# Moving a shared expert's products out of the routing stretch of a two-layer MoE trunk, and preloading a fifth routed expert in their place

## The chip, the cores and the metric

The kernel runs on one core of one Trainium2 chip. The metric is the device time of one execution in microseconds (us). Before the change the median of three runs is 1306.58 us (1305.34 to 1309.5).

## The reference

The model has two layers on x of 256 tokens by 1024. Layer 0 mixes tokens by differential attention, layer 1 by a gated linear recurrence; each is followed by a layer norm, a mixture of experts and another layer norm. All is float32. The change touches the mixture of experts alone, which is this:

```python
def swiglu(x, w_gate_up, w_down):
    gate, up = jnp.split(x @ w_gate_up, 2, axis=-1)
    return (jax.nn.silu(gate) * up) @ w_down
...
    idx, w = route(xf, w_router, bias)
    y = routed_experts(xf, idx, w, w_gate_up, w_down) + swiglu(xf, ws_gate_up, ws_down)
```

There are 64 routed experts of inner width 256. Every token picks 8 of them; one shared expert of the same size takes all tokens. An expert's gate-up weights are 1024 by 512 (2 MiB) and its down weights 256 by 1024 (1 MiB), so a layer streams 64 times 3 MiB of routed weights once, and 3 MiB of the shared expert.

## The kernel before, in words

It is written engine by engine: one block each for SyncE (SP, which issues all the DMAs), TensorE (PE), ScalarE (ACT) and VectorE (DVE), in an order written out by hand, with a semaphore wait ahead of each use. A wait of SP stands in its stream, so all the DMAs behind it wait as well.

**Slots.** Weights of routed experts live in five slots. Slot 0's gate-up part is one half of the tile `stream` (buffer 0) and its down part the lower half of buffer 1; slots 1 and 2 are in `w_gu` and `w_dn`, slots 3 and 4 in `odd`. `stream` also carries the mixer's weights, in an order fixed by the list `ITEMS` (L105 to L110), which ends each layer with the shared expert's gate-up weights (`sgu`, 2 MiB, buffer 0) and the down weights of the first expert of slot 0 (`dn0`, 1 MiB, buffer 1). The upper half of buffer 1 takes the gain and bias of the second layer norm (`ln_second`, L222).

**Groups and turns.** Experts are worked in groups whose tokens share the 128 rows of TensorE: the first two groups of a layer hold two experts each (`first_groups`, L960), whose weights are loaded before the routing is known (`load_fixed`, L375). Then twelve turns follow, `it` from 0 to 11, each of a group of three experts (`u` = 0, slots 0 to 2) and one of two (`u` = 1, slots 3 and 4): `step`, L1002. For a group TensorE gathers tokens by one-hot products (`gather`, L768), multiplies by gate-up (`gate_up`, L797; in quarters for the very first group, L812), turns the hidden rows (`turn_hidden`, L819), multiplies by down (`down`, L836) and scatters to the sum in four PSUM banks (`scatter`, L847). ScalarE copies from PSUM and takes the silu (all through one helper, L1211), VectorE multiplies, makes one-hots and splits numbers in two parts.

**What releases a load.** Slot s of turn `it` is loaded when the same slot's use in the turn before has ended: gate-up after `gu_ps`, down after `dn_ps` (`load_group`, L424). In turn 0 and turn 1 this is cut finer: quarters and halves (`load_first_turn`, L391; `load_gate_halves`, L436). In `load_first_turn` slot 0's gate-up weights come after the pieces of slots 1 to 4 and after both tiles of the shared gate-up product (`sh_ps`, L415).

**The shared expert.** It has a gate-up product per tile of 128 tokens (`shared_gate_up`, L854, 8 matrix products, each recorded as two). TensorE issues it in pieces while it waits for the routing: one piece behind the first router product, one behind the second transposition of x, seven before `positions` (L887), one behind it, and the last six, of the second tile, in `first_groups` between `turn_hidden` and `down` of the first group. The hidden rows are turned by `turn_shared` (L878), twice in `first_groups`. Its down weights are loaded to x (L525, x being free once it is split in two), and `shared_down` (L929) is issued ahead of turn 2. `residual` (L940) adds the scaled x ahead of turn 4.

**The routing** is a chain between engines: router product, sigmoid (ACT), top-k (DVE, up to `chosen_ok`, L1789), `positions` (PE), table and one-hots (DVE, L1795 and L1753), first gather (PE), sorted table (PE), `order_ok` (DVE, L1817), which SP needs for the addresses of turn 0. `keep_warm(n)` (L577) is n matrix products whose result nobody reads.

## Time and profile before

| | us |
|---|---|
| median of three runs | 1306.58 |
| the profiled execution's own time | 1306.77 |
| its span in the profile | 1304.8 |
| TensorE busy | 1223.7 (94% of the span) |
| VectorE, ScalarE busy | 290.2, 342.3 |
| moved by the DMA queues | 455.13 MB, mean 349 GB/s |

Times in the trace are counted from the span's start. TensorE's busy time counts records whose ends are modelled, and overlapping ones once, so 94% doesn't say that it works at its peak. "GB/s" is what all 16 DMA engines moved. The expert stretch of layer 0 lies between about 160 and 637 us, that of layer 1 between about 815 and 1294 us.

### The profile page before, as it was taken

To read this page: it belongs to the slowest core of one execution; us is meant where nothing else is said; L and a number is where in the kernel's file an instruction comes from. 1 tells how busy PE (TensorE), PEld (TensorE's weight loads), DVE (VectorE), ACT (ScalarE), POOL (GpSimd) and SP (SyncE) were. 2 spreads that over 40 slices of the span, in tenths; PEclk is the share of its full clock that TensorE was granted. 3 is DMA by queue.
4 is the path that set the end of the run, shared out by engine and by line. 5 is a ranking of instruction groups with operands and counts; after the bars stand their busy time and mean duration, and the time that the engine had idled before them with its cause. 6 is when DMAs were issued, how large, how long until landed. Compare 5 with 4: busy or idle time off the path is not lost.

```text
span 1304.8 us, 19268 instructions
## 1 busy us (share of the span) xinstructions
PE 1223.7 (94%) x7421; PEld 618.9 (47%) x7422; DVE 290.2 (22%) x671; ACT 342.3 (26%) x881; POOL 0.2 (0%) x4
## 2 busy tenths in 40 slices
PE   9998999999999888899999999999999998889995
PEld 5454554444444443344478555544444444434442
DVE  1223542101111111110305924411011110111013
ACT  1234323222222122222114532232122222222221
POOL 0000000000000000000000000000000000000000
PEclk9999999999999999999999999999999999999998
DMA  8363679999999999999853347799999999999993
GB/s 292 129 265 122 251 290 390 423 422 424 426 423 424 427 425 425 425 424 420 310 212 130 130 153 280 284 377 422 422 427 425 422 426 427 424 425 424 426 419 157
DMA packets 66211, 455.13 MB, mean 349 GB/s; under 512 B 5984, under 2 KB 6384, under 8 KB 30832
## 3 DMA queue, kind: packets, MB, share of 16 engines
q1 hardware_dynamic: 66160, 454.41, 85.3%
q8 instruction: 37, 0.61, 0.2%
q14 instruction: 14, 0.11, 0.0%
HBM read 453.34 MB, written 1.05 MB: 348 GB/s over the span
## 4 chain that ended last, share of the span: by engine, by line
PE 67%; DMA 26%; DVE 2%; ACT 2%; issue 1%; SPq 1%; DVEq 0%
PE ps L797 21%; DMA odd<-in_moe_w_gate_up 19%; PE ps L590 9%; PE ps L836 8%; PE ps L768 5%; PE ps L601 4%; PE ps L617 4%; DMA w_dn<-in_moe_w_down 4%; PE ps L847 4%; DMA w_gu<-in_moe_w_gate_up 2%; PE ps L858 2%; PE ps L947 1%; DMA stream<-in_hgrn_w_in 1%; PE ps L812 1%; PE ps L936 1%
## 5 line engine op out<-in xcount | busy, mean ns | idle before, releaser
L1211 ACT ACTIVATE work<-ps 128x512 f32<-128x512 f32 (+3 forms) x254 | 120.3, 476 | 604.7 <-PE ps L797 423.1
L797 PE MATMUL ps<-odd,work 128*64 128x512 f32 x832 | 198.1, 628 | 32.0 <-DMA odd<-in_moe_w_gate_up 30.7
L797 PE MATMUL ps<-stream,work 128*32 128x512 f32 x768 | 171.1, 598 | 13.0 <-DMA w_gu<-in_moe_w_gate_up 10.0
L797 PE MATMUL ps<-w_gu,work 128*32 128x512 f32 x768 | 171.2, 598 | 0.0
L590 PE MATMUL ps<-stream,xT 128*128 128x512 f32 x320 | 142.8, 597 | 0.3 <-ACT xT L1211 0.2
L1876 DVE TENSOR_TENSOR y_lo<-ps,y_hi 128x512 fp32r<-128x512 f32 x104 | 71.9, 692 | 301.5 <-ACT y_hi L1211 301.5
L797 PEld LDWEIGHTS ps<-odd,work 128*64 128x64 f32 x832 | 66.3, 144 | 150.6 <-issue 150.6
L1871 DVE SCALAR_TENSOR_TENSOR work<-work,small,ps 128x256 f32<-128x256 f32 x52 | 25.0, 481 | 477.5 <-ACT work L1211 462.9
L768 PE MATMUL ps<-pick,x_hi 128*128 128x256 f32 x416 | 114.2, 307 | 0.0
L768 PEld LDWEIGHTS ps<-pick,x_hi 128*128 128x128 f32 x416 | 78.9, 190 | 58.9 <-issue 58.9
L768 PE MATMUL ps<-pick,x_lo 128*128 128x256 f32 x416 | 103.5, 282 | 0.0
L797 PEld LDWEIGHTS ps<-stream,work 128*32 128x32 f32 x768 | 49.7, 110 | 112.9 <-issue 112.5
L836 PE MATMUL ps<-odd,work 128*64 128x512 f32 x416 | 100.3, 604 | 0.9 <-ACT work L1211 0.9
L1211 ACT ACTIVATE y_hi<-ps 128x512 fp32r<-128x512 f32 x104 | 62.2, 598 | 129.3 <-PE ps L836 129.3
L836 PE MATMUL ps<-w_dn,work 128*32 128x512 f32 (+1 forms) x416 | 94.4, 595 | 0.0
L836 PE MATMUL ps<-stream,work 128*32 128x512 f32 x384 | 87.1, 594 | 7.6 <-ACT work L1211 5.7
L590 PEld LDWEIGHTS ps<-stream,xT 128*128 128x128 f32 x320 | 58.9, 190 | 68.1 <-issue 66.0
L847 PE MATMUL ps<-y_hi,place 128*128 128x512 f32 x208 | 87.6, 421 | 1.2 <-DVE y_lo L1876 1.2
L847 PE MATMUL ps<-y_lo,place 128*128 128x512 f32 x208 | 82.3, 396 | 0.0
L768 PEld LDWEIGHTS ps<-pick,x_lo 128*128 128x128 f32 x416 | 79.0, 190 | 0.4 <-issue 0.4
L847 PEld LDWEIGHTS ps<-y_hi,place 128*128 128x128 f32 x208 | 39.1, 188 | 49.4 <-issue 35.2
L617 PE MATMUL ps<-stream,odd 128*128 128x512 f32 x128 | 56.3, 594 | 1.2 <-issue 0.8
(223 smaller groups left out, 1061.4 us busy)
## 6 DMA issues: line engine op xcount, KB each, us to landing
w_gu<-in_moe_w_gate_up SPq DMA_DIRECT2D x40, 2048.0 KB, 23.0
odd<-in_moe_w_gate_up SPq DMA_DIRECT2D x40, 2048.0 KB, 24.2
w_dn<-in_moe_w_down SPq DMA_DIRECT2D x52, 1024.0 KB, 25.0
odd<-in_moe_w_down SPq DMA_DIRECT2D x48, 1024.0 KB, 21.8
stream<-in_moe_w_gate_up SPq DMA_DIRECT2D x20, 2048.0 KB, 17.4
stream<-in_moe_w_down SPq DMA_DIRECT2D x24, 1024.0 KB, 23.7
odd<-in_moe_w_gate_up SPq DMA_DIRECT2D x24, 1024.0 KB, 17.1
w_gu<-in_moe_w_gate_up SPq DMA_DIRECT2D x16, 1024.0 KB, 16.3
```

Of the source, the lines that this page charges most:

```text
L590: t = pe.matmul(ps[:, unit_bank(n), :], xT[:, j, tt * P:(tt + 1) * P], w[:, j, :], start=(j == 0), stop=(j == J - 1))
L601: t = pe.matmul(ps[:, n % 4, i * SEQ:(i + 1) * SEQ], w[:, j, c:c + P], xT[:, j, :], start=(j == 0), stop=(j == J - 1))
L617: t = pe.matmul(ps[:, tt * HALVES + c, :], oT[:, h, tt * P:(tt + 1) * P], w[:, h, :], start=(h == 0), stop=(h == HEADS - 1))
L768: t = pe.matmul(ps[:, bank, i * 2 * P:(i + 1) * 2 * P].rearrange("p (u c) -> p u c", u=2), half[:, tt, j, :], pick[:, :, tt, :], start=(n ...
L797: t = pe.matmul(ps[a:b, bank, :], xg[:, u, j, a:b], gate_up_of(s)[:, j * BANK:(j + 1) * BANK], start=(j == 0), stop=(j == J - 1))
L812: t = pe.matmul(ps[a:a + SLOTS, 5, :], xg[:, 0, j, a:a + SLOTS], gate_up_of(s)[:, j * BANK:(j + 1) * BANK], start=(j == 0), stop=(j == J - 1))
L836: t = pe.matmul(ps[a:b, 5 + 2 * half, :], hidT[:, u, f, a:b], down_of(s)[:, at:at + BANK], start=(f == 0), stop=(f == FT - 1))
L847: t = pe.matmul(ps[:, tt * HALVES + half, :], place[:, u, tt * P:(tt + 1) * P], y[:, half, :], start=first and y is y_hi, stop=last and y ...
L858: t = pe.matmul(ps[:, SHARED_BANK[tt], :], xT[:, j, tt * P:(tt + 1) * P], w[:, j * BANK:(j + 1) * BANK], start=(j == 0), stop=(j == J - 1))
L1211: return nc.scalar.activation(out_, in_, func, **kw)
L1871: stt(out=hid[:, u, :], in0=silu[:, u, :], scalar=gate_slot[:, u:u + 1], in1=ps[:, bank, FF:2 * FF], op0=ALU.mult, op1=ALU.mult).then_inc( ...
L1876: tt_op(y_lo[:, half, :], ps[:, 5 + 2 * half, :], y_hi[:, half, :].bitcast(F32), ALU.subtract).then_inc(ylo_ok, 1)
```

## The change

The shared expert's gate-up product is taken out of the routing stretch. Tile 0 runs as a whole ahead of turn `it` = 5, tile 1 ahead of `it` = 7, both in PSUM bank 7; `turn_shared` stands between the two halves of `down` in those turns; `shared_down` runs ahead of `it` = 9, and `residual` ahead of `it` = 3. Where the product's pieces stood, `keep_warm` is issued: 3 products in place of the piece behind the second transposition, 16 ahead of `positions`, 3 behind it; nothing stands in for the piece behind the first router product, nor for the six in `first_groups`. `turn_hidden` of the first group comes ahead of `turn_list` and `turn_pick` there.

The loads follow. Buffer 0 of `stream` takes the gate-up weights of slot 0's first expert (`gu0`) where it took the shared ones. The shared gate-up weights are loaded as two halves of 1 MiB: one to the upper half of buffer 1 where `ln_second` was loaded, one to x where the shared down weights were. The shared down weights go to `xT` and are issued, with `ln_second`, between the two groups of turn 8. Slot 0's load and the wait for `sh_ps` leave `load_first_turn`.

The loops over turns are split: on TensorE, turns 5 and 7 stand outside of loops, and loops hold turn 2, turns 3 and 4, turn 6, turn 8, turns 9 and 10. ScalarE and VectorE are split alike.

```diff
...
 GROUPS = 2 + 2 * TURNS
-SHARED_AT, RESIDUAL_AT = 2, 4
+RESIDUAL_AT, SHARED_AT, SHARED_DOWN_AT = 3, (5, 7), 9
...
-    ITEMS += [("sgu", _layer, 0), ("dn0", _layer, 0)]
+    ITEMS += [("gu0", _layer, 0), ("dn0", _layer, 0)]
...
         sh_act, sh_hidden = part(work, 4992, FF), part(work, 5248, FF)
-        sh_down = x.rearrange("p a d -> p (a d)")
+        sh_down = xT.rearrange("p j t -> p (j t)")
+        sh_gate_up = [x.rearrange("p a d -> p (a d)"), stream[:, 1, DN:2 * DN]]
         silu, hid, hidT = part(work, 2048, 2, FF), part(work, 2560, 2, FF), part(work, 3072, 2, FT, P)
...
             def load_ln(dst, layer, c, arrived):
                 for i, v in enumerate((ln_gain, ln_bias)):
                     sp.dma_start(dst[:, i * D:(i + 1) * D], v[layer, c:c + 1, :].broadcast_to([P, D])).then_inc(arrived, 16)
+
+            def load_shared_gate_up(layer, part_):
+                w = shared_w_gate_up[layer].rearrange("(p j) n -> p (j n)", j=J)
+                sp.dma_start(sh_gate_up[part_], w[:, part_ * GU // 2:(part_ + 1) * GU // 2]).then_inc(sgu_in, 16)

             def load_fixed(layer, p, gates, downs):
...
                         piece(s, i, 2)
-                sp.wait_ge(sh_ps, TT * (layer + 1))
-                piece(0, 0, 1)
...
                 load_item(k)
-                load_ln(ln_second, layer, 1, ln2_in)
+                load_shared_gate_up(layer, 1)
                 k += 1
                 sp.wait_ge(x_ready, 4 * layer + 2)
                 load_fixed(layer, 1, (), (1,))
                 sp.wait_ge(xT_ps, 2 * (2 * layer + 2))
                 sp.wait_ge(x_split, TT * (layer + 1))
-                sp.dma_start(sh_down, shared_w_down[layer].rearrange("(p j) n -> p (j n)", j=FT)).then_inc(sdn_in, 16)
+                load_shared_gate_up(layer, 0)
                 load_first_turn(layer)
                 load_second_turn(layer)
-                with sp.Fori(2, TURNS - 1) as it:
+                with sp.Fori(2, SHARED_AT[1] + 1) as it:
+                    for u in range(2):
+                        load_group(layer, it, u)
+                load_group(layer, SHARED_AT[1] + 1, 0)
+                sp.wait_ge(sh_ps, TT * (layer + 1))
+                sp.dma_start(sh_down, shared_w_down[layer].rearrange("(p j) n -> p (j n)", j=FT)).then_inc(sdn_in, 16)
+                load_ln(ln_second, layer, 1, ln2_in)
+                load_group(layer, SHARED_AT[1] + 1, 1)
+                with sp.Fori(SHARED_AT[1] + 2, TURNS - 1) as it:
                     for u in range(2):
                         load_group(layer, it, u)
                 load_last_turn(layer)
...
+                def shared_gate_up(tt):
+
+                    pe.wait_ge(sgu_in, 32 * (layer + 1))
+                    pe.wait_ge(ylo_ok, 2 * (base + 2 + 2 * SHARED_AT[tt]))
+                    for j in range(J):
+                        w = sh_gate_up[2 * j // J]
+                        at = j % (J // 2) * BANK
+                        t = pe.matmul(ps[:, 7, :], xT[:, j, tt * P:(tt + 1) * P], w[:, at:at + BANK],
                                       start=(j == 0), stop=(j == J - 1))
-                    if js[-1] == J - 1:
-                        t.then_inc(sh_ps, 1)
+                    t.then_inc(sh_ps, 1)

                 pe.wait_ge(router_in, 16 * (layer + 1))
                 for tt in range(TT):
                     turn_x(2 * layer + 1, tt)
-                    if tt == 0:
-                        keep_warm(4)
-                    else:
-                        shared_gate_up(0, range(1, 2))
+                    keep_warm((4, 3)[tt])
                     xT_wait(2 * layer + 1, tt)
                     for j in range(J):
                         t = pe.matmul(ps[:, 4, tt * NE:(tt + 1) * NE], xT[:, j, tt * P:(tt + 1) * P], w_router[:, j, :],
                                       start=(j == 0), stop=(j == J - 1))
-                    if tt == 0:
-                        shared_gate_up(0, range(0, 1))
...
                     sort_table()
-                    pe.wait_ge(sh_hid, TT * layer + 1)
                     gate_up_quarter(g, 0, gates)
-                    turn_shared(0)
                     gather(g, 2, bank=7)
                     gate_up_quarter(g, 1, gates)
                     gather(g, 3, bank=1)
                     pe.wait_ge(gates_ok, layer + 1)
                     turn_pick(g, 0, ((0, 2), True))
                     gate_up(g + 1, 1, (3, 4), gates, halves=True, bank=7)
+                    turn_hidden(g, 0)
                     turn_list()
                     turn_pick(g + 1, 1, ((2, 2), False))
-                    pe.wait_ge(shT_ev, TT * layer + 1)
-                    turn_hidden(g, 0)
-                    shared_gate_up(1, range(2, J))
                     down(g, 0, 0, (1, 2), downs)
                     pe.wait_ge(hid_ok, g + 2)
                     down(g, 0, 1, (1, 2), downs)
-                    turn_shared(1)
                     gather(g + 2, 0)
                     pe.wait_ge(ovf_ok, layer + 1)
                     for half in range(HALVES):
                         scatter(g, 0, half, first=True)
-                    pe.wait_ge(shT_ev, TT * (layer + 1))
                     turn_hidden(g + 1, 1)
...

-                def step(it, u, halves=False, rest=0, last=False):
...
                     down(g, u, 0, slots, downs)
+                    if shared is not None:
+                        turn_shared(shared)
                     if ahead:
                         gather(g + 1, 2)
...

-                shared_gate_up(0, range(2, J))
-                shared_gate_up(1, range(0, 1))
+                keep_warm(16)
                 positions()
-                shared_gate_up(1, range(1, 2))
+                keep_warm(3)
                 pe.wait_ge(x_split, TT * (layer + 1))
                 base = layer * GROUPS

                     step(0, u, halves=True)
                 for u in range(2):
                     step(1, u, rest=16 * (2 * layer + 1))
+                steps(2, RESIDUAL_AT)
+                residual()
+                steps(RESIDUAL_AT, SHARED_AT[0])
+                for tt, it in enumerate(SHARED_AT):
+                    shared_gate_up(tt)
+                    step(it, 0, shared=tt)
+                    step(it, 1)
+                    steps(it + 1, (SHARED_AT[1], SHARED_DOWN_AT)[tt])
                 shared_down()
-                steps(SHARED_AT, RESIDUAL_AT)
-                residual()
-                steps(RESIDUAL_AT, TURNS - 1)
+                steps(SHARED_DOWN_AT, TURNS - 1)
                 step(TURNS - 1, 0, rest=16 * (2 * layer + 2))
...
                         act.wait_ge(sh_hid, TT * layer + tt)
-                    f(sh_act, ps[:, SHARED_BANK[tt], 0:FF], ACT.Silu).then_inc(sh_silu, 1)
+                    f(sh_act, ps[:, 7, 0:FF], ACT.Silu).then_inc(sh_silu, 1)

...
                     gathered(g, 1, bank=2)
-                    shared_turned(0)
                     gathered(g, 2, bank=7)
...
                     for half in range(HALVES):
                         high_part(g, half)
-                    shared_turned(1)
                     gathered(g + 2, 0)
                     hidden_turned(g + 1, 1)
...

-                def step(it, u, last=False):
+                def step(it, u, shared=None, last=False):
                     g = it * 2 + (base + 2 + u)
                     ahead = u == 1 and not last
+                    if shared is not None:
+                        shared_silu(shared)
                     gate_silu(g, u)
...
                         high_part(g, half)
+                        if half == 0 and shared is not None:
+                            shared_turned(shared)
                         if ahead:
...
-                shared_silu(0)
+                def steps(a, b):
+                    with act.Fori(a, b) as it:
+                        for u in range(2):
+                            step(it, u)
+
                 first_groups()
-                with act.Fori(0, TURNS - 1) as it:
-                    for u in range(2):
-                        step(it, u)
+                steps(0, SHARED_AT[0])
+                for tt, it in enumerate(SHARED_AT):
+                    step(it, 0, shared=tt)
+                    step(it, 1)
+                    steps(it + 1, (SHARED_AT[1], TURNS - 1)[tt])
...
                 tt_op(table[:, :, 1, :], score, chosen, ALU.mult)
-                shared(layer, 0)
                 dve.wait_ge(pos_ps, layer + 1)
...
                     hidden(base + 1, 1, bank=7)
-                    shared(layer, 1)
                     one_hot(base + 2, FIXED, 0, columns_of(2), slot)
...
-                def step(it, u, last=False):
+                def step(it, u, tile=None, last=False):
                     g = it * 2 + (base + 2 + u)
+                    if tile is not None:
+                        shared(layer, tile)
                     if u == 1 and not last:
...
```

## Rows read from the trace of the kernel before

**Rows 1.** The page: busy us and instructions by engine; the chain's shares by engine.

```profile
PE 1223.7 (94%) x7421; PEld 618.9 (47%) x7422; DVE 290.2 (22%) x671; ACT 342.3 (26%) x881; POOL 0.2 (0%) x4
...
PE 67%; DMA 26%; DVE 2%; ACT 2%; issue 1%; SPq 1%; DVEq 0%
```

**Rows 2.** Stretches: us; engines' busy us (records); PE clock; DMA share, GB/s.

```profile
170.00:182.00 12.00, 12.00 (x70) 7.03 (x70) 6.97 (x30) 3.04 (x6) 0.00 (x0) 1.00 0.41 131
182.00:206.00 24.00, 24.00 (x114) 11.42 (x112) 3.78 (x10) 6.07 (x20) 0.00 (x0) 1.00 1.01 395
206.00:224.00 18.00, 17.85 (x134) 7.93 (x134) 1.86 (x3) 5.89 (x19) 0.00 (x0) 1.00 0.93 361
224.00:588.00 364.00, 338.60 (x2098) 158.65 (x2090) 46.76 (x95) 87.60 (x242) 0.00 (x0) 0.98 1.01 425
...
878.00:1282.00 404.00, 378.26 (x2330) 176.76 (x2322) 50.49 (x101) 96.26 (x266) 0.00 (x0) 0.98 1.01 423
422.90:459.88 36.98, 33.18 (x204) 15.86 (x205) 4.46 (x9) 8.64 (x24) 0.00 (x0) 0.95 1.01 425
```

**Rows 3.** The chain in order of time, layer 0: start us, us, what.

```profile
213.10 7.00 PE ps L797 x64
...
244.59 7.00 PE ps L797 x64
...
412.68 27.22 DMA odd<-in_moe_w_gate_up
440.04 8.80 PE ps L797 x32
```

**Rows 4.** Timeline of SP, layer 0: start us, us, DMAs issued, merged by line.

```profile
177.28 7.85 SPq L399 DMA_DIRECT2D w_gu<-in_moe_w_gate_up  x8
188.67 4.04 SPq L399 DMA_DIRECT2D odd<-in_moe_w_gate_up  x4
197.80 0.34 SPq L399 DMA_DIRECT2D stream<-in_moe_w_gate_up  x1
201.53 0.85 SPq L419 DMA_DIRECT2D w_dn<-in_moe_w_down  x2
210.83 0.85 SPq L422 DMA_DIRECT2D odd<-in_moe_w_down  x2
216.88 0.34 SPq L446 DMA_DIRECT2D stream<-in_moe_w_gate_up  x1
```

**Rows 5.** Timeline of TensorE, ScalarE and VectorE, routing and first groups of layer 0.

```profile
153.58 1.16 PE L577 MATMUL ps<-place 128*128 128x512 f32 x4
...
162.12 6.23 PE L858 MATMUL ps<-stream,xT 128*128 128x512 f32 x14
...
166.73 0.29 DVE L1789 TENSOR_TENSOR work<-work 128x128 f32<-128x128 f32 x1
...
168.18 0.33 PE L892 MATMUL ps<-work,cst 128*128 128x64 f32 x2
...
175.89 0.51 PE L884 MATMUL ps<-cst,work 128*128 128x128 f32 x2
...
192.45 5.32 PE L858 MATMUL ps<-stream,xT 128*128 128x512 f32 x12
...
193.34 0.38 ACT L1211 ACTIVATE work<-ps 128x256 f32<-128x256 f32 x1
...
197.70 3.65 PE L836 MATMUL ps<-w_dn,work 128*64 128x512 f32 x16
```

**Rows 6.** The page: instruction queue (packets, MB, share); a DMA group, us to landing.

```profile
q8 instruction: 37, 0.61, 0.2%
...
odd<-in_moe_w_gate_up SPq DMA_DIRECT2D x40, 2048.0 KB, 24.2
```

**Rows 7.** TensorE groups at 400:412 and 584:596: busy, mean ns | idle before.

```profile
L797 PE MATMUL ps<-odd,work 128*64 128x512 f32 x32 | 8.8, 712 | 1.9 <-DMA odd<-in_moe_w_gate_up 1.9
...
L797 PE MATMUL ps<-odd,work 128*64 128x512 f32 x32 | 7.1, 594 | 1.8 <-DMA odd<-in_moe_w_gate_up 1.8
```

More of the change, by code:

```diff
@@ L113 @@
 HGRN_COLUMNS = [2048, 1024, 1536, 0, 512, 2560, 3072, 3584]
-SHARED_BANK = [5, 3]
 TURN_BANK = [4, 5, 4, 5, 0, 1, 2, 3]
 def arrived(k):
-    return 16 * sum(ITEMS[i][0] != "dn0" for i in range(k % 2, k + 1, 2))
+    return 16 * sum(ITEMS[i][0] not in ("gu0", "dn0") for i in range(k % 2, k + 1, 2))
 def unit_bank(n):
@@ L314, in build_trunk @@
         dn_ps, yhi_ok, ylo_ok, moe_ps = sem("dn_ps"), sem("yhi_ok"), sem("ylo_ok"), sem("moe_ps")
-        sdn_in, zeros_ok = sem("sdn_in"), sem("zeros_ok")
+        sgu_in, sdn_in, zeros_ok = sem("sgu_in"), sem("sdn_in"), sem("zeros_ok")
         load_ps, dup_ok = sem("load_ps"), sem("dup_ok")
@@ L345, in last_use @@
             return {"in": (proj_ps, 12 * layer + 2 * c + 2), "out": (outp_ps, 4 * layer + c + 3),
-                    "sgu": (gu_ps, GROUPS * layer + GROUPS - 1), "dn0": (dn_ps, 2 * GROUPS * layer + 2 * GROUPS - 2)}[name]
+                    "gu0": (gu_ps, GROUPS * layer + GROUPS - 1), "dn0": (dn_ps, 2 * GROUPS * layer + 2 * GROUPS - 2)}[name]
         @block.sync
@@ L364, in load_item @@
                     src = w[0].rearrange("(h p) n -> p h n", p=P)[:, :, c * BANK:(c + 1) * BANK]
-                elif name == "sgu":
-                    dst, src = buf, shared_w_gate_up[layer].rearrange("(p j) n -> p (j n)", j=J)
+                elif name == "gu0":
+                    dst, src = buf, expert_gu(layer, FIXED)
                 else:
                     dst, src = buf[:, 0:DN], expert_dn(layer, FIXED)
-                sp.dma_start(dst, src).then_inc(dn_in[0] if name == "dn0" else stream_in[k % 2], 16)
+                sp.dma_start(dst, src).then_inc({"gu0": gu_in[0], "dn0": dn_in[0]}.get(name, stream_in[k % 2]), 16)
             def load_ln(dst, layer, c, arrived):
@@ L852, in experts @@
             def experts(layer):
-                def shared_gate_up(tt, js):
-                    w = item("sgu", layer, 0)
-                    for j in js:
-                        t = pe.matmul(ps[:, SHARED_BANK[tt], :], xT[:, j, tt * P:(tt + 1) * P], w[:, j * BANK:(j + 1) * BANK],
+                def shared_gate_up(tt):
[5 more added lines that the diff above has]
+                        t = pe.matmul(ps[:, 7, :], xT[:, j, tt * P:(tt + 1) * P], w[:, at:at + BANK],
                                       start=(j == 0), stop=(j == J - 1))
-                    if js[-1] == J - 1:
-                        t.then_inc(sh_ps, 1)
+                    t.then_inc(sh_ps, 1)
                 pe.wait_ge(router_in, 16 * (layer + 1))
@@ L1000, in first_groups, with step @@
                     turn_pick(g + 2, 0, ((FIXED, 3), False))
-                def step(it, u, halves=False, rest=0, last=False):
+                def step(it, u, halves=False, rest=0, shared=None, last=False):
                     g = it * 2 + (base + 2 + u)
@@ L1855, in shared @@
                     dve.wait_ge(shT_ps, TT * layer + tt)
-                tt_op(sh_hidden, sh_act, ps[:, SHARED_BANK[tt], FF:2 * FF], ALU.mult).then_inc(sh_hid, 1)
+                tt_op(sh_hidden, sh_act, ps[:, 7, FF:2 * FF], ALU.mult).then_inc(sh_hid, 1)
             def experts(layer):
@@ L1901, in experts, with steps @@
                 first_groups()
-                with dve.Fori(0, TURNS - 1) as it:
-                    for u in range(2):
-                        step(it, u)
+                def steps(a, b):
+                    with dve.Fori(a, b) as it:
+                        for u in range(2):
+                            step(it, u)
+                steps(0, SHARED_AT[0])
+                for tt, it in enumerate(SHARED_AT):
+                    step(it, 0, tile=tt)
+                    step(it, 1)
+                    steps(it + 1, (SHARED_AT[1], TURNS - 1)[tt])
                 step(TURNS - 1, 0)
```

1 line of the change is left out of this document (removed).

## The prediction, made before the changed kernel ran

> **What bounds the kernel now.** I read the chain that ended last first [rows 1]: 67% TensorE, 26% DMA. The reader should not take that for "two thirds TensorE-bound", since a chain only says who released whom. So I went to the stretches [rows 2]. From 224 to 588 us the DMA engines move 425 GB/s with a share of 1.01, from 878 to 1282 us 423 GB/s: they are full for all but the start of both expert stretches, also where the chain runs over TensorE. The chain in order of time [rows 3] shows the two paces. An early turn takes TensorE 244.59 - 213.10 = 31.5 us; a later one takes 36.98 us, from 422.90 to 459.88 [rows 2], with TensorE waiting for weights. A turn brings 5 times 3 MiB; 1 MiB is 1.049 MB, at 425 GB/s 2.47 us, so 15 MiB take 37.0 us: the later pace is that of the DMA. A load of slots 3 and 4 lands 24.2 us after its issue [rows 6], and the pair's own 4 MiB are 9.9 us of that, so some 14 us of work is queued ahead of it. Roughly that much TensorE can be late before a DMA engine idles.
>
> So the end of an expert stretch is: the moment from which the queues stay full, plus the bytes still to come, plus a tail that the change leaves alone. In layer 0 that moment is the first load of turn 1, issued at 216.88 [rows 4]. Check: eleven turns and the next item of 2 MiB are 167 MiB, 412 us, which gives 629; the queues are full in the rows up to 588 and the stretch ends at about 637, the last group's work included. What counts is what the change does to that moment and to the bytes behind it.
>
> **What it takes out.** (a) Ahead of `positions`: the seven products run from 162.12, but `chosen_ok` comes at 166.73 + 0.29 = 167.02 and `positions` starts at 168.18 [rows 5]. Sixteen keep-warm products, at (1.16 - 0.4) / 3 = 0.25 us each [rows 5], end near 166.5, so `positions` starts at about 167.1: 1.1 us earlier, and with it the first gather, the sorted table, `order_ok` and SP's first pieces. (b) The first `turn_shared`: 0.27 us between its start at 175.89 and the next gather. (c) The six products of the second tile, 192.45 to 197.70: 5.25 us. They hide something. After the change `turn_hidden` comes 0.34 us earlier than `turn_pick`'s end, so ScalarE's copy of the hidden rows, which ran at 193.34 for 0.38 us behind `placed` [rows 5], runs at 193.68 to 194.06 (old clock), and `down` starts at 194.1 instead of 197.70: 3.6 us won, 1.6 us of new idle time. (d) The second `turn_shared`, 0.25 us. Sum: 1.1 + 0.27 + 3.6 + 0.25 = 5.2 us by the start of turn 0. In layer 1 the same rows repeat, with `positions` 0.9 us earlier by the same view there: 5.0 us. Bounds: 4.0 (half of the new idle time again) to 6.8 (no idle time at all).
>
> **What that does to the DMA.** I follow the queue by issue times; the latency is the same before and after. Before: the eight quarter pieces, the last issued at 185.13, are done by 187.6; the halves of slots 3 and 4 (188.67 and about 192.4) keep it busy to 198.5, slot 0's 2 MiB (197.80) to 203.5, the downs of slots 1 and 2 (201.53) to 208.4; idle to 210.83; 2 MiB to 215.8; idle to 216.88. That is 3.5 us of idle time; the row of 206 to 224 us has 361 of 425 GB/s, which is 2.7 us. After: the pieces 1.1 to 1.4 us earlier, the halves to 197.1, no load of slot 0, the downs (196.3) to 202.0, idle to 205.6, to 210.5, idle to 211.7. The queues are full from 211.7 instead of 216.88: 5.2 us earlier.
>
> But nothing was taken from the bytes. Preloaded before: shared gate-up 2, `dn0` 1, `ln_second` 1, shared down 1 MiB. After: `gu0` 2, `dn0` 1, shared gate-up 2. Five and five. `ln_second` and the shared down weights, 2 MiB, now travel in turn 8, where the queues are full, while the 2 MiB of slot 0 travelled before at 197.80, where they were going to have idle time. Price: 2 times 2.47 = 4.93 us. Layer 0: 4.93 - 5.2 = -0.3 us. Layer 1: 4.93 - 5.0 = -0.1 us. By the bounds of the shift each layer lies between -1.9 and +0.9 us.
>
> A page speaks against the change here: the Trainium skill, DMA: Bandwidth & Descriptors, section Where 436 GB/s comes from, says that loads from HBM are held by the memory's side at some 358 GB/s per core. The moved 2 MiB would then cost 5.86 us, and the sum would be 1.9 us higher over both layers. The 425 GB/s held for 364 us [rows 2] disagree with it, and the sum goes by the row.
>
> **What it adds in the turns.** Each tile of the shared product is 16 records at (168.18 - 162.12) / 14 = 0.43 us, 6.9 us, before turns 5 and 7; `shared_down`, also 16 records, moves from turn 2 to turn 9, `residual` from 4 to 3. TensorE has 37.0 - 31.5 = 5.5 us to spare per turn there. Turn 5 overruns by 6.9 + 0.5 - 5.5 = 1.9 us, turn 7 by 1.4, turn 9 not at all, since 4.9 us of DMA were put in front of it. The cover is the 14 us of queued work; I cost this at nothing. SP's new wait on `sh_ps` stands behind turn 8's first group, whose own wait on `dn_ps` comes after tile 1, so it holds nothing up. The silu, product and copy per tile on ScalarE and VectorE (under 0.5 us each) run beside the 7 us gate-up product.
>
> **Program size.** A turn is 204 + 205 TensorE records [rows 2]. Written out or as a loop body, a layer had 5 turns and has 10 now, so 10 more turns of code are fetched. Instructions brought were 0.61 MB for 0.2% of the span, 2.6 us, or 4.3 us per MB [rows 6]; the static TensorE records before were 7421 + 7422 [rows 1] less 14 repeated turns of 409, 9,100, so at most 67 B each, and the added 4,090 are 0.27 MB. At 2.35 (the rate of the data) to 4.3 us per MB: 0.6 to 1.2 us, nearly all while the queues are full. I take 1.0, as instructions' own row is the nearer one; the low end is nothing, if fetching slips in.
>
> **Sum** against the profiled execution, 1306.77: -0.3 - 0.1 + 1.0 = 1307.4. The median of the runs is 0.2 lower, 1306.58, so 1307.2 is forecast: no change. This kernel's measurement tells about 0.3% (3.9 us) from nothing.
>
> **Rivals.** (1) *Faster: the 5 us pass through.* If the end followed TensorE, or if the moved 2 MiB fell into idle time, both layers would gain their shift: 1306.6 - 10.2 + 1.0 = 1297.4. For it: the 67% of the chain [rows 1]. Against it: 425 GB/s since 224 us [rows 2]. 7%. (2) *Slower: the clock.* New idle time of some 0.9 us behind the first router product, 0.6 us before `positions` and 1.6 us before `down`, with light matrix products between. After 1.9 us of idle time a gate-up product took 8.8 us, after 1.8 us 7.1 [rows 7]; so a drop from 2.4 to 1.2 GHz costs at least 1.7 us, and it decides if it falls ahead of 211.7 in both layers, where nothing covers it: +3.4 with one drop each, up to +7 with two: 1310.6 to 1314. The Trainium skill, TensorE: Matmul & The Clock Gate, section What's actually happening, has the clock held down by default and released by activity, which by itself favours this rival; the two rows say that gaps of this size fall on either side. 10%. (3) *Slower: late tiles.* If the cover were not there, the overruns would show: 3.3 us per layer, 1313.8. Against it: 24.2 us to landing. 4%. (4) *The preload does nothing by itself*: slot 0's weights were on time before (turn 0 starts behind `scatter`, not behind a DMA), so if program size also costs nothing, 1306.2. Inside the forecast's case, 15% of it.
>
> **Chances.** Forecast with (4): 79%; its own range is 1303 to 1310.5 (shift bounds -3.8 and +1.8, program 0 to 1.2, spread of the medians about 1.5), of which I leave 7% below 1302.7. So faster 0.14, same 0.72, slower 0.14. The range 1302 to 1311.5 leaves out rival 1, half of 2 and 3, and some 5% of tails.
>
> **What would show it.** Right: `positions` about 1 us after the end of the keep-warm products' 4 us; `down` of the first group behind a wait for ScalarE of about 1.6 us; the first load of turn 1 issued near 211.7; no slot 0 load among turn 0's; 425 GB/s without a dip from about 219 to 588, turns 5, 7 and 9 included; waits for DMA starting one or two turns earlier; the end of layer 0 within 2 us of before. Wrong: a stretch with less than 415 GB/s inside turns 5 to 9 (rival 3), a clock under 1.00 between 158 and 212 (rival 2), or an end of layer 0 that is 5 us earlier (rival 1).

## The result, and the profile after

The changed kernel takes 1313.05 us (median of 7 runs, 1310.1 to 1313.28) against 1306.76 (1305.34 to 1309.5, 7 runs) before: ratio 1.0041, 95% interval 1.0028 to 1.0053. It is **slower by 0.4%**; "no change" was forecast, at 1307.2 with a range up to 1311.5. The profiled execution took 1313.08 us, span 1311.3, 6.3 more than the one shown before.

The page after: busy us and instructions of TensorE; the chain's shares; the instruction queue.

```profile
PE 1236.5 (94%) x7465; PEld 622.4 (47%) x7466; DVE 290.5 (22%) x671; ACT 342.9 (26%) x881; POOL 0.2 (0%) x4
...
q8 instruction: 54, 0.88, 0.3%
...
PE 68%; DMA 24%; DVE 3%; ACT 2%; issue 1%; SPq 1%; DVEq 0%
```

The shares hardly move, so they tell nothing of the cause. The stretches do (us; engines' busy us and records; clock; DMA share; GB/s), the last three being parts of turns 5, 7 and 9, which now hold the shared tiles and the shared down pass:

```profile
170.00:182.00 12.00, 12.00 (x67) 8.23 (x66) 7.52 (x31) 2.07 (x4) 0.00 (x0) 0.86 0.37 134
...
206.00:224.00 18.00, 17.85 (x138) 7.77 (x137) 2.56 (x4) 5.84 (x20) 0.00 (x0) 1.00 0.90 347
224.00:588.00 364.00, 347.69 (x2101) 159.66 (x2104) 44.80 (x91) 87.86 (x244) 0.00 (x0) 0.98 1.01 424
878.00:1282.00 404.00, 385.75 (x2354) 177.78 (x2354) 51.23 (x103) 99.17 (x276) 0.00 (x0) 0.98 1.01 424
380.00:412.00 32.00, 31.87 (x186) 13.40 (x187) 3.50 (x8) 6.63 (x22) 0.00 (x0) 1.00 1.01 425
452.00:484.00 32.00, 31.87 (x184) 12.77 (x180) 3.72 (x8) 6.52 (x21) 0.00 (x0) 1.00 1.01 424
532.00:564.00 32.00, 31.68 (x186) 13.24 (x186) 3.98 (x8) 6.23 (x20) 0.00 (x0) 1.00 1.01 422
```

Two things stand there. The DMA engines are as full as in [rows 2], through the three longer turns too: the late work of TensorE is covered. And the first row has a clock of 0.86 where [rows 2] has 1.00. Finer stretches and the timeline of TensorE (start us, us, what, idle time before) show where:

```profile
168.00:170.00 2.00, 1.38 (x13) 1.38 (x13) 1.36 (x8) 0.00 (x0) 0.00 (x0) 1.00 0.97 397
170.00:172.00 2.00, 2.00 (x10) 1.71 (x10) 1.86 (x10) 0.00 (x0) 0.00 (x0) 0.59 1.04 430
172.00:174.00 2.00, 2.00 (x12) 2.00 (x12) 0.49 (x3) 0.54 (x2) 0.00 (x0) 0.56 0.32 131
174.00:176.00 2.00, 2.00 (x17) 1.56 (x17) 0.00 (x0) 0.93 (x3) 0.00 (x0) 1.00 0.03 8
```

```profile
161.85 1.97 PE L881 MATMUL ps<-w_router,xT 128*128 128x64 f32 x16 [0.92 <-ACT xT L1219]
163.63 3.92 PE L587 MATMUL ps<-place 128*128 128x512 f32 x16
168.62 0.43 PE L899 MATMUL ps<-work,cst 128*128 128x64 f32 x2 [1.08 <-DVE work L1804]
...
170.21 1.51 PE L587 MATMUL ps<-place 128*128 128x512 f32 x3
...
195.90 3.65 PE L846 MATMUL ps<-w_dn,work 128*64 128x512 f32 x16 [1.54 <-ACT work L1219]
```

The keep-warm products end at 167.55. After 1.08 us of idle time come five groups of narrow products, and at 170.2 TensorE runs at about half speed, 1.2 GHz instead of 2.4, for most of 4 us: three keep-warm products take 1.51 us, where the same three take 0.94 at full clock. The gap before `down` is 1.54 us, as worked out (1.6), and costs nothing here. In layer 1 of the same trace the clock falls twice, and elsewhere: among the keep-warm products ahead of `positions`, and behind the gap before `down`. The rows of layer 1 (columns as above):

```profile
822.00:826.00 4.00, 4.00 (x12) 3.13 (x12) 3.20 (x30) 0.28 (x1) 0.00 (x0) 0.57 1.02 430
852.00:856.00 4.00, 3.15 (x8) 0.93 (x10) 1.22 (x4) 0.75 (x3) 0.00 (x0) 0.63 1.01 424
```

What SP issues after in layer 0 is then (start us, us, DMAs):

```profile
199.74 0.85 SPq L421 DMA_DIRECT2D w_dn<-in_moe_w_down  x2
208.80 0.85 SPq L424 DMA_DIRECT2D odd<-in_moe_w_down  x2
214.84 0.34 SPq L448 DMA_DIRECT2D stream<-in_moe_w_gate_up  x1
```

No load of slot 0 is left. Everything up to attention's end differs by chance between two traces (below), so I count from the start of the second router product: 160.30 us before (154.94 + 5.36 from the trace), 161.85 after. The first load of turn 1 comes 56.58 us behind it in [rows 4] and 52.99 us here: 3.6 us earlier, not 5.2.

The last difference is in layer 1's mixer. The chain in order of time, around it:

```profile
759.05 3.63 PE ps L600 x8
762.68 1.19 PE ps L1163 x80
763.88 1.56 issue
765.44 0.26 PE ps L1163 x4
```

Between two of 84 small products TensorE stands for 1.56 us, and neither a semaphore nor a DMA released it. I read it as waiting for instructions; the trace doesn't name what it waited for. The trace before has no such row there. Instructions come in 54 packets, 37 before.

### The profile page after: what moved, and what is told of

Same layout as the page of the kernel before. It is cut to its first block, busy times and chain, and to the rows that moved or that the text cites. A ratio compares the mean times of both kernels' runs of the same rounds, so it can differ in the third digit from the quotient of the medians.

```text
span 1311.3 us, 19002 instructions
## 1 busy us (share of the span) xinstructions
PE 1236.5 (94%) x7465; PEld 622.4 (47%) x7466; DVE 290.5 (22%) x671; ACT 342.9 (26%) x881; POOL 0.2 (0%) x4
## 4 chain that ended last, share of the span: by engine, by line
PE 68%; DMA 24%; DVE 3%; ACT 2%; issue 1%; SPq 1%; DVEq 0%
PE ps L807 21%; DMA odd<-in_moe_w_gate_up 21%; PE ps L600 9%; PE ps L846 9%; PE ps L778 5%; PE ps L627 4%; PE ps L611 4%; PE ps L857 4%; PE ps L871 2%; DMA w_dn<-in_moe_w_down 2%; PE ps L954 1%; DMA stream<-in_hgrn_w_in 1%; PE ps L822 1%; PE ps L943 1%; ACT work L1219 1%
## 5 line engine op out<-in xcount | busy, mean ns | idle before, releaser
L1219 ACT ACTIVATE work<-ps 128x256 f32<-128x256 f32 (+3 forms) x254 | 120.5, 477 | 607.4 <-PE ps L807 408.3
L807 PE MATMUL ps<-odd,work 128*64 128x512 f32 x832 | 193.9, 620 | 29.7 <-DMA odd<-in_moe_w_gate_up 29.4
L846 PE MATMUL ps<-odd,work 128*64 128x512 f32 x416 | 100.3, 604 | 0.9 <-ACT work L1219 0.9
L807 PEld LDWEIGHTS ps<-stream,work 128*32 128x32 f32 x768 | 45.9, 110 | 106.9 <-issue 106.5
## 6 DMA issues: line engine op xcount, KB each, us to landing
stream<-in_moe_w_down SPq DMA_DIRECT2D x24, 1024.0 KB, 20.7
```

Of the source, the lines that this page charges most:

```text
L807: t = pe.matmul(ps[a:b, bank, :], xg[:, u, j, a:b], gate_up_of(s)[:, j * BANK:(j + 1) * BANK], start=(j == 0), stop=(j == J - 1))
L846: t = pe.matmul(ps[a:b, 5 + 2 * half, :], hidT[:, u, f, a:b], down_of(s)[:, at:at + BANK], start=(f == 0), stop=(f == FT - 1))
L1219: return nc.scalar.activation(out_, in_, func, **kw)
```

## Experiments

Each ratio is against runs of the kernel before on the same chip, whose medians were 1306.39 us (beside a1, w1, w2, g1), 1305.85 (b2, w3, p1, d1) and 1305.97 (b6, p2, g2, g3). The table reads each trace in the same way: start of turn 0 after the second router product, in both layers; from that product to the end of the last down pass ("experts"); from the end of layer 0's last down pass to layer 1's second router product ("mixer"), and, under "instr.", TensorE's stops of over 0.1 us among those small products that nothing in the trace released.

| kernel | ratio | turn 0 | experts, layers 0 and 1 | mixer | instr. |
|---|---|---|---|---|---|
| before | 1 | +52.73, +52.73 | 474.43, 476.60 | 180.39 | 0 |
| b2 before again | - | +52.74, +52.71 | 474.92, 476.89 | 183.63 | 0 |
| g1 before, all loops split | 1.0024 | +52.74, +52.71 | 474.08, 476.13 | 180.73 | 0 |
| g2 TensorE's loop split | 1.0021 | +52.71, +52.72 | 474.37, 474.39 | 182.42 | 0.39 |
| g3 the others' split | 1.0006 | +52.71, +52.72 | 475.35, 473.14 | 181.45 | 0.25 |
| b6 turn 0 early | 0.9981 | +49.27, +48.80 | 472.87, 472.67 | 181.59 | 0.75 |
| after | 1.0041 | +49.15, +49.53 | 475.80, 478.06 | 182.46 | 1.56 |
| a1 changed again | 1.0036 | +49.48, +49.15 | 476.98, 476.41 | 182.32 | 1.34 |
| w1 first gaps filled | 1.0032 | +49.27, +49.28 | 475.62, 475.87 | 182.57 | 1.58 |
| w2 wider filler | 1.0058 | +48.75, +48.73 | 475.59, 477.52 | 184.87 | 2.62 |
| w3 all gaps filled | 1.0020 | +47.59, +47.59 | 474.19, 474.62 | 183.41 | 2.55 |
| p1 w3, code moved by 128 | 1.0020 | +47.60, +47.61 | 475.05, 475.16 | 183.32 | 1.72 |
| p2 w3, code moved by 911 | 1.0027 | +47.60, +47.61 | 475.01, 474.75 | 183.97 | 2.42 |
| d1 no shared down load | 0.9997 | +49.54, +48.16 | 473.80, 472.20 | 182.73 | 1.40 |

By the table the 6.5 us between the spans of before and after are 1.55 ahead of the second router product, 1.37 and 1.46 in the experts' stretches and 2.07 in the mixer.

**The controls.** a1 is the changed kernel, b2 the kernel before, both without an edit.

> The changed kernel once more, to see what of its 6.5 us longer span repeats. Theory A (all of it belongs to the change: a lower clock while the routing of each layer runs, some 1.6 us per layer in the expert stretches, and a stall of TensorE for instructions of 1.6 us in layer 1's mixer): the same three events stand in this trace, and the time is again 6 us over before. Rival B (part of it is chance, above all the 1.66 us which one attention product of 8 steps took longer in layer 0, 5.26 against 3.60 us, in code that the change leaves alone): that event is absent here, or falls elsewhere, while the two expert stretches repeat.

> The kernel before once more, for a second trace. The first router product started at 154.94 us there and at 155.97 to 157.33 in five kernels with the same code ahead of it. Theory (chance: the clock falls or not in the attention's last products): here it starts anywhere from 155 to 157.5. Rival (something of the other programs delays the attention): 154.9 again. In both, from layer 0's last down product to layer 1's second router product it is 180.4 again, without a stall of TensorE for instructions, and from a layer's second router product to its last down product 474 to 477 us.

a1: 1311.71 us, 1.0036 (1.0023 to 1.0049). The clock falls in both layers again, but not at the same places: in layer 0 twice (0.61 in 164 to 168 us, 0.57 in 194 to 198), in layer 1 once, at the first gather (0.57 in 829 to 833). The mixer stalls for 1.34 us. b2's trace was needed for what chance does to unchanged code: the second router product starts 1.3 us later than in the first trace, since in attention, 120 to 132 us, the clock is 0.86 and not 1.00 (0.72 in g1, g2 and b6, 0.86 in the trace after), and the mixer takes 3.2 us more. So 1.5 of the 6.3 us between the two traces shown is not the change.

**The gaps.** w1 fills the gaps ahead of and behind the router products and ahead of `positions`; w3 the one before `down` too. w2 has heavier filler products, of the size and number of the removed ones, in the places ahead of the first gather; it leaves the gap before `down` open.

```diff
 w1, against the changed kernel
-                    keep_warm((4, 3)[tt])
+                    keep_warm((4, 7)[tt])
...
+                    if tt == 0:
+                        keep_warm(3)
...
-                keep_warm(16)
+                keep_warm(20)
 w3, besides: in first_groups, ahead of down(g, 0, 0)
+                    for _ in range(6):
+                        pe.matmul(ps[:, 3, :], x_hi[:, 0, 0, :], x_hi[:, 0, 0:4, :].rearrange("t j p -> t (j p)"), start=True, stop=True)
 w2, in place of w1's
+                    pe.matmul(ps[:, 7, :], ident, cst[:, 0:BANK], start=True, stop=True)
...
-                keep_warm(16)
+                keep_warm_wide(7)
```

> Changed kernel with more keep-warm products where TensorE idles in the routing stretch: 3 behind the first router product (0.65 us of idle time there), 7 instead of 3 behind the second transposition (0.93 us), 20 instead of 16 ahead of the positions (1.07 us). Theory (new idle time lowers the clock, 0.86 in the 12 us from 170, and moves turn 0 by 1.7 us per layer): the clock stays at 1.00 from 158 to 212 us in layer 0 and likewise in layer 1, turn 0 starts 5 us earlier against its router product than before instead of 3.5, each expert stretch is 1.5 us shorter than the changed kernel's, 3 us in all. Rival (the light keep-warm products themselves do not hold the clock, idle time or not): the clock falls here as well and the time stays within 1 us of the changed kernel.

> Changed kernel with float32 products of constants, of the size of the shared expert's, in exactly the places and numbers of the removed ones in the routing stretch (1, 1, 7, 1), their results unread. Theory: the clock stays at 1.00; the positions start as late as before (1.1 us are given back), so turn 0 starts 4.1 us earlier than before against its router product instead of 3.5, and the kernel is some 1 us faster than the changed one. Rival that light products cannot hold the clock: this one keeps it and w1 does not. Rival that the fall of the clock has another cause in the first groups: it falls here too, and the time is 1 us per layer over the changed kernel's.

> w1 with six light products of x_hi, results unread, in the 1.5 us in which TensorE waits ahead of the first group's down product. In w1 the clock fell just there (down took 5.35 us, clock 0.57 from 194 to 198) and in the changed kernel ahead of the first gather or there. Theory (one fall of the clock per layer, 1.7 us, wherever the gap is left; with none left turn 0 starts 5.1 us ahead of before): turn 0 starts 47.6 us after the second router product (before 52.73, changed 49.15 to 49.53), each expert stretch is 1.7 us shorter than the changed kernel's 476.8, so about 475.1, and the kernel some 3 us faster than the changed one: 1308.5 to 1309.5. Rival (the expert stretches do not follow turn 0's start but are bound otherwise): turn 0 is earlier and the time is the changed kernel's.

w1: 1.0032 (1.0015 to 1.0048), no better than a1. Its first quarter starts 1.5 us earlier than in the trace after, but now the clock falls behind the gap before `down`, and the first down pass takes 5.35 us instead of 3.65 (timeline, then the stretches around it):

```profile
194.16 5.35 PE L846 MATMUL ps<-w_dn,work 128*64 128x512 f32 x16 [1.53 <-ACT work L1221]
```

```profile
190.00:194.00 4.00, 2.63 (x18) 1.26 (x14) 0.46 (x3) 1.66 (x7) 0.00 (x0) 1.00 1.03 403
194.00:198.00 4.00, 3.84 (x10) 1.18 (x12) 1.03 (x4) 0.33 (x2) 0.00 (x0) 0.57 1.00 420
```

w2: 1.0058 (1.004 to 1.0077). The clock doesn't fall in either layer, though the gap before `down` is as long as in w1:

```profile
194.95 3.65 PE L851 MATMUL ps<-w_dn,work 128*64 128x512 f32 x16 [1.53 <-ACT work L1226]
```

So the gap alone doesn't bring the fall; whether the heavier filler more than 20 us before it held the clock or chance did, two layers don't tell. The filler gives 1.1 us back ahead of `positions`, and w2's mixer stalls longest, 2.62 us. w3, with no gap left, tells whether the gaps are needed for a fall. The timeline of its TensorE:

```profile
162.00 4.82 PE L587 MATMUL ps<-place 128*128 128x512 f32 x20
167.00 0.43 PE L901 MATMUL ps<-work,cst 128*128 128x64 f32 x2 [0.17 <-DVE work L1808]
...
168.59 0.94 PE L587 MATMUL ps<-place 128*128 128x512 f32 x3
...
191.05 1.64 PE L991 MATMUL ps<-x_hi 128*128 128x512 f32 x6
192.73 3.65 PE L846 MATMUL ps<-w_dn,work 128*64 128x512 f32 x16
```

The clock is 1.00 in every stretch of the routing, turn 0 starts 5.14 us earlier than before in both layers, and 1.56 to 1.94 us earlier than in the trace after. p1 and p2, which have its filler, repeat this to 0.02 us. By medians w3 is 1308.94 us, 1.0020 (1.0006 to 1.0033). Its gain on a1, 0.0016 or 2.1 us, is within what the two intervals leave open; the traces carry this reading. The experts' stretches of w3, p1 and p2 have means of 474.75 and 474.84 us, those of after, a1 and w1 476.13 and 476.78: **the falls of the clock, one or two in a layer, cost 1.4 and 1.9 us**. The five whole traces of before's turns (b6 aside) have means of 474.63 and 475.43. So without the falls the change gives +0.12 and -0.59 us in the experts' stretches, -0.5 in all, where -0.4 was forecast. That they agree to 0.1 us is luck: the five traces of unchanged turns differ among themselves by 1.3 us in layer 0 and 3.75 in layer 1, and w2, without a fall, has 477.52 us in layer 1, of which its turn 0, 1.1 us later than w3's, explains a part.

The start of turn 0 is the sharper measure. Against w3's +47.6 it tells what a fall costs by its place, in the eight layers of after, a1, w1 and d1 (below; its routing is the changed kernel's):

| where the clock falls | seen in | turn 0 later by |
|---|---|---|
| at the first gather | after layer 0, a1 layer 1 | 1.56 us |
| before `down` | w1, both layers | 1.7 us |
| in the keep-warm products and before `down` | after layer 1, a1 and d1 layer 0 | 1.9 us |
| before the second router product | d1 layer 1 | 0.6 us |

A fall among the keep-warm products adds only 0.2 to 0.4 us, as TensorE waits for VectorE behind them in any case.

**The bytes.** d1 leaves out the load of the shared down weights, 1 MiB per layer, and the wait for it; the shared down pass reads what lies there.

```diff
-                sp.dma_start(sh_down, shared_w_down[layer].rearrange("(p j) n -> p (j n)", j=FT)).then_inc(sdn_in, 16)
...
-                    pe.wait_ge(sdn_in, 16 * (layer + 1))
```

> The changed kernel without the load of the shared expert's down weights and its wait (1 MiB per layer left out; the product still runs, on what xT holds). Theory (the queues are full from turn 1 to the last turn, so each MiB moved there costs 2.47 us): 4.9 us faster than the changed kernel, 1307 to 1308, both expert stretches shorter by 2.5 us. Rival (the load in turn 8 is hidden and the loss comes from the products put in turns 5, 7 and 9): within 1 us of the changed kernel.

1306.36 us, 0.9997 (0.9983 to 1.0012): 0.0039 below a1, 5.1 us for 2 MiB, where 2 times 2.47 = 4.9 was worked out. The two intervals leave about 2.5 us either way, so the size is rough, but that the moved bytes are not hidden is clear.

b6 asks the opposite: the kernel before without five of the six products of the second shared tile in `first_groups` (that part of the shared expert's output is left out), so turn 0 comes earlier and no byte is moved.

```diff
-                    shared_gate_up(1, range(2, J))
+                    shared_gate_up(1, range(J - 1, J))
```

> The kernel before, with five of the six products of the second shared tile left out of the first groups (its work is left out, so the shared expert's part of the output is wrong); no load, no loop and no byte is changed. 1.2 us idle before the first down pass may be new. Theory (what counts is the moment from which the queues are full plus the bytes behind it): turn 0 starts 3.2 to 3.6 us earlier in each layer, and as no byte is added the end follows it: ratio 0.9945 to 0.9955 (-6 to -7.2 us) if the clock stays at 2.4 GHz there, 0.997 if it falls once per layer in the new gap. Rival (an earlier turn 0 is swallowed by a later wait of the expert stretch): 0.999 to 1.000, and the stretch from the router to the last down is as long as before.

1304.74 us, 0.9981 (0.9968 to 0.9995): -2.5 us, and -0.7 at least, -4.2 at most. Neither expectation is met, though the interval reaches both the rival's 0.999 and the 0.997 of a fallen clock, and no clock fell: turn 0 is 3.5 and 3.9 us earlier, but the stretches of the experts are 1.8 and 2.8 us shorter than the means of before's traces. Two stretches of 12 us, both from 48 us behind the second router product, before and in b6, tell why:

```profile
208.30:220.30 12.00, 12.00 (x94) 5.16 (x93) 1.38 (x2) 3.28 (x11) 0.00 (x0) 1.00 0.90 337
```

```profile
210.53:222.53 12.00, 11.46 (x97) 4.95 (x99) 0.48 (x1) 3.29 (x15) 0.00 (x0) 1.00 1.01 419
```

Before, 337 of 425 GB/s leave 2.5 us of idle time; in b6 it is used up, and an earlier request finds the queues full. Megabytes moved since the second router product, summed from such stretches in layer 0, give a view that needs no theory:

| us behind it | 42 | 54 | 60 | 100 | 300 | 420 |
|---|---|---|---|---|---|---|
| before | 13.4 | 17.9 | 19.9 | 36.9 | 121.7 | 172.8 |
| b6 | 13.2 | 18.2 | 20.7 | 37.7 | 122.5 | 173.7 |
| w3 | 13.7 | 17.5 | 20.0 | 37.0 | 121.8 | 172.7 |
| after | 13.1 | 17.1 | 19.4 | 36.3 | 121.1 | 171.9 |

b6 is 0.8 MB ahead, 1.9 us at 425 GB/s, from 60 us to the end. w3 has 2 MiB less to load ahead of turn 1 and starts turn 1 5.1 us sooner; it is 0.4 MB behind at 54 us and level with before at 60: the trade of my sum, seen directly. After lies 0.6 MB, 1.4 us, behind at 100 us: the clock.

**The program.** g1 is the kernel before with every engine's turn loop split as in the change; g2 splits TensorE's alone, g3 all but TensorE's.

```diff
 g1 and g2, TensorE
-                steps(SHARED_AT, RESIDUAL_AT)
+                steps(2, 3)
+                steps(3, 4)
...
-                steps(RESIDUAL_AT, TURNS - 1)
+                steps(4, 5)
+                for it in (5, 7):
+                    for u in range(2):
+                        step(it, u)
+                    steps(it + 1, (7, TURNS - 1)[it == 7])
 g1 and g3, SP (ScalarE and VectorE as in the change)
-                with sp.Fori(2, TURNS - 1) as it:
+                with sp.Fori(2, 8) as it:
...
+                for u in range(2):
+                    load_group(layer, 8, u)
+                with sp.Fori(9, TURNS - 1) as it:
```

> The kernel before, with its loops over turns cut as the changed kernel's are (turns 5 and 7 written out on TensorE, ScalarE and VectorE; loops 2, 3, 4, 6 and 8 to 10; SyncE split at turn 8), and nothing else. Theory (program size costs by itself): about 17 more instruction fetches, 0.27 MB; 1 us in the full DMA queues, and perhaps a stall of TensorE for instructions of about 1.6 us in straight code such as layer 1's mixer: 1 to 3 us over before. Rival (nothing, the fetches slip in and the stall is chance): within 0.5 us of before.

> The kernel before with only TensorE's turn loop split as in the change (the other engines' loops whole, no other work). The kernel before with all loops split had a ratio of 1.0024. Theory (the cost of the larger program is TensorE's own fetching, as its turns are by far the longest code): 1.0015 to 1.003. Rival (it is the splitting of ScalarE's, VectorE's or SP's loops): 0.9995 to 1.0005. Third (the 1.0024 was the chance of the attention's clock): below 1.001 here and in the next.

> The kernel before with only ScalarE's, VectorE's and SP's turn loops split as in the change, TensorE's whole. Theory (TensorE's fetching is what costs): 0.9995 to 1.0005. Rival (the other engines' loops): 1.0015 to 1.003. Third (chance): below 1.001 here and in g2.

g1: 1308.75 us, 1.0024 (1.0011 to 1.0037); g2: 1308.74, 1.0021 (1.0008 to 1.0034); g3: 1306.92, 1.0006 (0.9991 to 1.0021). The same work with TensorE's code written out further costs 2.7 to 3.1 us; the other engines' loops cost nothing that shows, though g3's interval reaches g2's. Where the time goes in g1 and g2 their traces don't show: turn 0 and the stretches are those of before, and what they have more, ahead of the router, is attention's clock (g1 2.4 us). Averaged over a whole execution the granted clock is 0.979 and 0.980 in the 12 runs each of g1 and g2, against 0.984 to 0.985 in those of before beside them, 0.984 in g3, and 0.985 in w3, p1 and p2, which have the same split. So a part of g1's and g2's cost, or all of it, can be clock.

p1 and p2 put no-operations into the branch of layer 0 that is not taken, which moves all code of layer 1.

```diff
 p1, against w3 (p2 with 911)
+                        if layer == 0:
+                            for _ in range(128):
+                                pe.nop()
```

> w3 with 128 no-ops more in layer 0's overflow branch of TensorE, which is not taken: the same work, the code behind it 128 instructions further on. Theory (the 1.3 to 2.6 us in which TensorE waits for instructions at 763 us is a fetch of program that falls in the 3 MiB of loads issued at 757.9; where the fetch falls is a matter of position): the stall is gone from there or has another length, and the time from layer 0's last down product to layer 1's second router product goes from 182.4 to 180.5 to 181, or to another value that is not 182.4. Rival (the stall belongs to the work, not to the position): the same stall, 182.4.

> The changed kernel with all gaps filled (as w3), and 911 no-operation instructions in the branch of layer 0 that is not taken, so that TensorE's code of layer 1 lies where, by a count of instructions, it lies in the kernel before with more code, whose trace has no stall in the mixer. Theory (the 1.3 to 2.6 us in which TensorE waits for instructions in the mixer of layer 1 depend on where the small products lie in the fetched code): the stall is gone, layer 0's last down to layer 1's router takes 180.5 to 181.5 us instead of 183.4, ratio to before 0.9995 to 1.0007. Rival (the stall belongs to the larger program and not to its place): 1 to 2.5 us of waiting for instructions there as in w3 and p1, ratio 1.002.

p1: 1309.16 us, 1.0020 (1.0008 to 1.0032); p2: 1309.87, 1.0027 (1.0014 to 1.0041). w3's chain has two long stalls:

```profile
749.61 1.19 PE ps L1167 x80
750.81 1.03 issue
...
760.59 1.04 PE ps L1167 x71
761.63 1.39 issue
```

p1 turns them into 0.48 and 1.11 us (each has a small stop of 0.13 besides), p2 into 0.37, 0.13, 0.48 and 1.44. So size and place change with where the code lies, but at p2's distance the stall was to vanish and did not: my count of where it would fit was wrong, and the place alone is not shown to be the cause. Nor is the size alone: g1 and g2 bring 54 packets as the changed kernel does, and wait 0 and 0.39 us. Over all traces the waiting is 1.34 to 2.62 us in the eight with the changed turns and 0 to 0.75 in the six with before's; the mixers' means are 183.2 and 181.7 us. At w3's first stall the DMA engines move nothing but an occasional packet of 16 KB every 3.5 to 4.3 us, so contention with weights does not explain that one.

## Why the prediction was wrong

The sum was 1306.8 - 0.3 - 0.1 + 1.0 = 1307.4. Two terms failed; by the measurements it is 1306.8 - 0.5 + 3.3 + 3.1 = 1312.7 (3.1 from g1), and the trace after took 1313.1. That the two are so close is in part luck: 1.5 us of the trace's difference is attention's clock, which no term holds.

**Failed: the 5.2 and 5.0 us of "What it takes out", in its steps (a) and (c), with the clock left to rival 2 at 10%.** Of the idle times the one before `down` came out as worked out (1.54 us against 1.6); ahead of `positions` it was 1.08 instead of 0.6, as the keep-warm products ended sooner, and 0.65 and 0.92 us lie ahead of it. I took them as free, with narrow products between them, and they are not: in the three traces with all of them open (after, a1, d1) the clock fell once or twice in each layer, nine times in six layers, and in w1, with only the last one open, once in each. Turn 0 started 3.2 to 3.6 us earlier instead of 5.2 and 5.0 (4.6 in one layer of d1). With all gaps filled (w3) it was 5.14. Rival 2 had the place, the price (at least 1.7 us a fall; 1.4 and 1.9 found in a layer) and, at +3.4, the amount. That two falls in a layer cost hardly more than one, and not the +7 of its upper end, it did not have. Its chance was wrong. [Rows 7] show one product at 712 ns a record after 1.9 us of idle time and one at 594 after 1.8: I read that as a coin toss that needs two falls, though each layer has four gaps in a row, most of them new, and one fall is enough. The shared products that the change removed here were cover for the clock, besides the cover for ScalarE's copy that I did find. The Trainium skill, TensorE: Matmul & The Clock Gate, section What's actually happening, has the gate held down by default and opened by activity; by that rule, and w3's trace (clock 1.00 through both routing stretches) agrees, a product taken out of a place full of waits has to be replaced for its activity.

**Failed: the size of "Program size", 1.0 us with a bound of 1.2.** I priced the added instructions by the time of their packets in the DMA queue. g1 measures 3.1 us (1.4 to 4.8), and w3, whose stretches are those of before, still lies 2.6 us above it (0.8 to 4.3). At least a part of the price is not bandwidth: in every trace with the changed turns TensorE stands still for 1.3 us or more in layer 1's mixer, far from the turns that grew. g1's trace has none of that and a lower clock instead, so that g1's 3.1 us and the changed kernel's are one thing is argued by their size, not shown. The Trainium skill, Runtime: NRT & Kernel Launch, section Instruction fetch mechanics, has each engine refill its instruction memory in blocks of 16 KiB while it runs. The trace agrees: the instruction queue moves 54 packets of about 16 KB in the changed kernel (0.88 MB) and 37 before.

**Missed, without effect on the sum:** rival 1's price. It let 5 us of earlier turn 0 pass through if no bytes were added. b6 shows that such a shift is capped by the idle time in the queues, 2.5 us before; about 1.9 us passed.

**Held.** The end of an expert stretch is set by full queues and the bytes behind them: 423 to 425 GB/s, and d1's 5.1 us for 2 MiB. The preload of slot 0 frees nothing, as five complete items stand against five. With the falls gone the layers come to -0.5 us against -0.4, within a spread that is larger than either. The tiles in turns 5 and 7 and the down pass in turn 9 cost nothing: 425, 424 and 422 GB/s. TensorE's first wait for routed weights ends at 288 us (0.26 us long) where it ended at 403 before, some three turns earlier; one or two were forecast. Rival 3 did not occur.

**Open:** where g1's and g2's 0.2% lies, how much of it is clock, why the stall sits where it does and whether it is instructions that TensorE waits for, why the clock falls at one gap and not at another, and why attention's clock differs from run to run.

## What to carry to other kernels

Matrix products taken out of a stretch full of waits are also the engine's activity: list the idle gaps that their removal opens as one group, and price one fall of the clock if any can bring it. Read the clock of every layer and of a second trace before you say where it falls. An earlier start is worth at most the idle time that the queues still have ahead of the full stretch; sum the bytes moved up to fixed times to see it. Splitting a loop around moved work is not free even where bandwidth is: measure the kernel before with nothing but its loops split.

## What the runs showed of the hardware

- With idle times of 0.65, 0.92, 1.08 and 1.54 us in the routing stretch TensorE fell from 2.4 to 1.2 GHz once or twice a layer (nine times in six layers), at places that change between traces of one program, and rose again each time: the granted clock was 0.59 and 0.56, and 1.00 at 174 us. With the first three filled it fell at the last (w1, both layers); with heavier filler it did not, though the last stood open (w2, both layers); with all filled it stayed at 1.00 (w3, p1, p2).
- TensorE stood still up to 2.62 us at a time (w2) in straight-line code of small products (80 in 1.19 us), released by no semaphore and no DMA, in w3 once with the DMA engines otherwise idle.
- One core's 16 DMA engines moved 424 GB/s for 364 and for 404 us on end.
- TensorE's written-out turns, with the work unchanged, cost 0.21 to 0.24%, at a mean granted clock 0.004 to 0.005 lower.
